# Second expert layer of a two-block network: weights as whole matrices in a ring of nine places, three of them in scratch, gate rows and features

### Which function is being tuned?

```python
def hier_moe(h, w_rg, b_rg, w_re, b_re, w_g, w_u, w_d):
    ...
    combine = jnp.einsum('nk,nke->ne', weights,
                         jax.nn.one_hot(expert_id, N_EXPERTS_2, dtype=jnp.float32)).astype(h.dtype)
    y = jnp.zeros_like(hf)
    for e in range(N_EXPERTS_2):
        act = jax.nn.silu(hf @ w_g[e]) * (hf @ w_u[e])
        y = y + combine[:, e:e + 1] * (act @ w_d[e])
    return y.reshape(B, S, D)
...
    x = x + gate1 * mixed
    h2 = rms_norm(x, norm2_g[l]) * (1 + scale2) + shift2
    y_moe = hier_moe(h2, ...)
    x = x + gate2 * y_moe
return rms_norm(x, norm_f_g)
```

### What was edited?

**Pieces and places.** A load is now one whole matrix of one expert, 2.097 MB, in one DMA. The 96 pieces go in the order of group, kind (gate, up, down) and expert through nine places, in the order 5, 4, 6, 0, 1, 2, 3, 7, 8. Places 0 to 5 are the halves of the three buffers. Place 6 lies in scratch above what the experts use, place 7 in the end of scratch and the first gate rows, place 8 in `hT` and `xn`. For that `hT` and `xn` become one tensor `hx`, `gate` and `gate2` the end of `scr`, and the mixer's scratch is carved in another order.

**When a piece goes.** The first nine go behind `attn_done` (5, 4, 6), `stream2_used` 5 (0, 1) and 6 (2, 3), `backT` 8 (7), `hs_part` and `hs_left` 16 (8). Each later one goes when the piece nine before it has been consumed, which is counted for a kind's four matrices at once. The last down set goes as four first halves and then four second halves.

**PE.** It waits for four matrices of a kind together (`landed2`), on four semaphores in turn, and for the second halves of the last set apart. The zeroing product is bf16 ones by zeros and doesn't read `hT`. `rowf`, the last norm's row, moves from `gate` to `gate2`, and its load on POOL behind `backT` 8. PE's, DVE's and ACT's loops over groups are written out.

```diff
+PLACES2 = [5, 4, 6, 0, 1, 2, 3, 7, 8]
+SETS2 = 4
+PIECES2 = [(g, kind, j) for g in range(NG2) for kind in range(3) for j in range(G2)]
+RING2 = {piece: PLACES2[i % len(PLACES2)] for i, piece in enumerate(PIECES2)}
+LAST_SET = NG2 * 3 - 1
...
+        spare = {6: scr[:, NS - 3 * SLOT_WORDS:NS - SLOT_WORDS], 7: scr[:, NS - SLOT_WORDS:NS + SLOT_WORDS], 8: hx[:, 0:2 * SLOT_WORDS]}
...
+            def consumed2(piece):
+
+                g, kind, _ = piece
+                if kind < 2:
+                    sp.wait_ge(S["e2_gateup"], 4 * g + 2 * kind + 2)
+                else:
+                    sp.wait_ge(S["e2_down"], 2 * g + 2)
+
+            def load2(i, rows_of=slice(None), late=0):
+
+                g, kind, j = piece = PIECES2[i]
+                w = A[("w_expert_gate_2", "w_expert_up_2", "w_expert_down_2")[kind]][0, g * G2 + j]
+                src, dst = long_rows(w, F2 // P if kind == 2 else KD), piece_view2(piece)
+                sp.dma_start(dst[:, rows_of, :], src[:, rows_of, :]).then_inc(S[f"ring{late + i // G2 % SETS2}"], 16)
...
+            sp.wait_ge(S["attn_done"], 1)
+            fill((5, 4, 6))
             sp.wait_ge(S["stream2_used"], 5)
-            load2(0, 0)
-            sp.wait_ge(S["attn_done"], 1)
-            load2(0, 2)
+            fill((0, 1))
             sp.wait_ge(S["stream2_used"], 6)
-            load2(0, 1)
...
+            fill((2, 3))
+            sp.wait_ge(S["backT"], 8)
+            fill((7,))
+            sp.wait_ge(S["hs_part"], 16)
+            sp.wait_ge(S["hs_left"], 16)
+            fill((8,))
+            for i in range(len(PLACES2), G2 * LAST_SET):
+                consumed2(PIECES2[i - len(PLACES2)])
+                load2(i)
+
+            half = F2 // P // 2
+            for i in range(G2 * LAST_SET, len(PIECES2)):
+                consumed2(PIECES2[i - len(PLACES2)])
+                load2(i, slice(0, half))
+            for i in range(G2 * LAST_SET, len(PIECES2)):
+                load2(i, slice(half, 2 * half), late=SETS2)
...
-                mm(PS[n][:, :], zeros[:], hT[:, 0:2, :].rearrange("p k t -> p (k t)"), start=True, stop=False)
-            pe.wait_ge(S["rank_ready"], 2)
+                mm(PS[n][:, :], zeros[:, 0:P // 2].bitcast(BF16), outer(ones[:].bitcast(BF16), 2), start=True, stop=False)
+
+            def landed2(g, kind):
+
+                turn, part = divmod(3 * g + kind, SETS2)
+                pe.wait_ge(S[f"ring{part}"], 16 * RING_USES[part] + 16 * G2 * (turn + 1))
```

More of the change, by code:

```diff
@@ L371, in two_block_network @@
         TBr = zg.rearrange("p b d -> p (b d)")[:, 0:2048].rearrange("p (h j) -> p h j", h=HEADS2)
-        rowf = gate[:, 0, :]
+        rowf = gate2[:, 0, :]
         band = BUF[2][:, 2048:4096].rearrange("p (g s t) -> p g s t", g=4, s=NB)
@@ L389, in piece_view, with piece_view2 @@
             return slot_words(piece).rearrange("p (k n) -> p k n", k=F1 // P if piece[1] == 2 else KD)
[L390 to L391 removed]
+        assert NS - 3 * SLOT_WORDS >= SPARE2, SPARE2
+        spare = {6: scr[:, NS - 3 * SLOT_WORDS:NS - SLOT_WORDS], 7: scr[:, NS - SLOT_WORDS:NS + SLOT_WORDS], 8: hx[:, 0:2 * SLOT_WORDS]}
+        def piece_view2(piece):
+            s = RING2[piece]
+            words = W[:, 2 * s * SLOT_WORDS:(2 * s + 2) * SLOT_WORDS] if s < SLOTS // 2 else spare[s]
+            return words.rearrange("p (k n) -> p k n", k=F2 // P if piece[1] == 2 else KD)
         wv = {n: BUF[s] for n, s in STREAM}
@@ new lines, in load2, with fill @@
+            def load2(i, rows_of=slice(None), late=0):
[3 more added lines that the diff above has]
+                sp.dma_start(dst[:, rows_of, :], src[:, rows_of, :]).then_inc(S[f"ring{late + i // G2 % SETS2}"], 16)
+            def fill(places):
+                for place in places:
+                    load2(PLACES2.index(place))
@@ L692, in _ @@
                                  channel_multiplier=1), S["tb_ready"])
+            pool.wait_ge(S["backT"], 8)
+            pool.dma_start(rowf, A["norm_f_g_2"].partition_broadcast(P)).then_inc(S["poolw_loaded"], 16)
         @block.scalar
@@ L826, in experts @@
                 rows_out(0)
[L827 to L835, removed]
+                for g in range(NG):
+                    body(g, last=g == NG - 1)
                 def item(i, n):
@@ L1337, in experts @@
                 over_list(L)
[L1338 to L1346, removed]
+                for g in range(NG):
+                    body(g, g % 2, first=g == 0, last=g == NG - 1)
                 combine(NG - 1).then_inc(S["over_done"], 1)
@@ L1587, in _ @@
             for n in range(4):
-                mm(PS[n][:, :], zeros[:], hT[:, 0:2, :].rearrange("p k t -> p (k t)"), start=True, stop=False)
-            pe.wait_ge(S["rank_ready"], 2)
+                mm(PS[n][:, :], zeros[:, 0:P // 2].bitcast(BF16), outer(ones[:].bitcast(BF16), 2), start=True, stop=False)
+            def landed2(g, kind):
+                turn, part = divmod(3 * g + kind, SETS2)
+                pe.wait_ge(S[f"ring{part}"], 16 * RING_USES[part] + 16 * G2 * (turn + 1))
             def gate_and_up2(g):
[L1592 to L1595, removed]
+                for kind in range(2):
+                    landed2(g, kind)
+                    for k in range(KD):
@@ L1601, in down2 @@
+                        if k % 4 == 3:
+                            m.then_inc(S["e2_gateup"], 1)
             def down2(g):
[L1603 to L1611, removed]
+                landed2(g, 2)
@@ new lines, in down2 @@
+                for c in range(F2 // P):
+                    if c == 2 and 3 * g + 2 == LAST_SET:
+                        late = SETS2 + LAST_SET % SETS2
+                        pe.wait_ge(S[f"ring{late}"], 16 * RING_USES[late] + 16 * G2)
+                    for h in range(2):
+                        for j in range(G2):
+                            m = mm(PS[6 + h][j * CAP2:(j + 1) * CAP2, :], aT[:, c, j * CAP2:(j + 1) * CAP2],
+                                   piece_view2((g, 2, j))[:, c, h * 512:(h + 1) * 512], start=(c == 0), stop=(c == F2 // P - 1))
+                    if c % 2:
+                        m.then_inc(S["e2_down"], 1)
@@ L2108, in experts @@
                 over_list(L)
[L2109 to L2117, removed]
+                for g in range(NG):
+                    body(g, g % 2, last=g == NG - 1)
                 def item(i, n):
```

55 lines of the change are left out of this document (16 added, 39 removed).

### What did one profiled run look like?

How to read it: one execution, slowest core, us unless ns; L and a number is a source line. 1 busy time by engine, 2 the same in 40 slices (tenths; PEclk the granted TensorE clock), 3 DMA queues, 4 the chain that set the end, 5 groups by cost and what they waited for, 6 DMA issues and landing times.

```text
span 1523.0 us, 21627 instructions
## 1 busy us (share of the span) xinstructions
PE 1241.4 (82%) x8940; PEld 628.8 (41%) x8940; DVE 360.9 (24%) x932; ACT 181.5 (12%) x346; POOL 95.3 (6%) x125
## 2 busy tenths in 40 slices
PE   4999889899998989989796999887675675675764
PEld 2763335555555545545446544453221221221211
DVE  1498653611111101111113153323000000000002
ACT  1210200411111111111112012021000000000001
POOL 2398000000000000000001000000000000000000
PEclk9999979999999989999998999987788877778877
DMA  9875993269999999999967324445999999999993
GB/s 338 311 281 193 395 412 139 111 262 405 419 420 420 420 420 420 420 421 419 420 255 267 151 89 168 183 182 202 421 421 421 420 422 421 422 422 422 421 422 150
DMA packets 85980, 507.59 MB, mean 333 GB/s; under 512 B 8310, under 2 KB 9558, under 8 KB 36356
## 3 DMA queue, kind: packets, MB, share of 16 engines
q1 hardware_dynamic: 84804, 502.98, 80.9%
q0 software_dynamic: 944, 3.29, 0.7%
q10 hardware_dynamic: 144, 0.07, 0.0%
HBM read 505.25 MB, written 1.06 MB: 332 GB/s over the span
## 4 chain that ended last, share of the span: by engine, by line
PE 56%; DMA 32%; DVE 8%; SPq 2%; issue 2%; ACT 1%; DVEq 0%; ACTq 0%
DMA W<-in_w_expert_down 12%; DMA W<-in_w_expert_up 10%; PE PS L1432 10%; DMA W<-in_we_up 7%; PE PS L1300 5%; PE PS L1443 5%; PE PS L1287 4%; PE PS L1501 4%; PE PS L1597 3%; PE PS L1609 3%; PE PS L936 2%; DMA W<-in_w_ada 2%; PE PS L1173 2%; PE PS L1461 2%; PE PS L1577 2%; PE PS L1562 2%
## 5 line engine op out<-in xcount | busy, mean ns | idle before, releaser
L1597 PE MATMUL PS<-W,scr 128*32 128x512 f32 x1024 | 178.3, 862 | 121.6 <-DMA W<-in_w_expert_up 61.5
L1432 PE MATMUL PS<-W,scr 128*32 128x256 f32 (+1 forms) x2752 | 191.6, 400 | 30.9 <-DMA W<-in_we_up 26.6
L2098 DVE TENSOR_TENSOR scr<-scr,PS 128x256 f32<-128x256 f32 (+1 forms) x33 | 23.5, 712 | 664.5 <-PE PS L1597 386.4
L1432 PEld LDWEIGHTS PS<-W,scr 128*32 128x32 f32 (+1 forms) x2752 | 116.0, 120 | 113.8 <-issue 64.3
L1597 PEld LDWEIGHTS PS<-W,scr 128*32 128x32 f32 x1024 | 40.8, 150 | 257.5 <-issue 112.0
L1300 PE MATMUL PS<-scr 128*128 128x512 f32 x264 | 122.1, 605 | 2.5 <-ACT scr L824 2.5
L1609 PE MATMUL PS<-W,scr 128*32 128x512 f32 x512 | 72.7, 719 | 37.5 <-DMA W<-in_w_expert_down 36.6
L1287 PE MATMUL PS<-scr 128*128 128x128 bf16 x1584 | 93.8, 219 | 0.0
L1287 PEld LDWEIGHTS PS<-scr 128*128 128x128 bf16 x1584 | 91.2, 98 | 1.5 <-issue 1.1
L1443 PE MATMUL PS<-W,scr 128*32 128x512 f32 (+1 forms) x688 | 91.1, 596 | 0.7 <-DVE scr L2101 0.7
L813 ACT COPY scr<-PS 128x512 f32<-128x512 f32 x66 | 38.7, 586 | 437.8 <-PE PS L1287 437.8
(11 more groups left out here) (410 smaller groups left out, 1172.6 us busy)
## 6 DMA issues: line engine op xcount, KB each, us to landing
W<-in_we_gate SPq DMA_DIRECT2D x64, 1024.0 KB, 19.2
W<-in_we_up SPq DMA_DIRECT2D x64, 1024.0 KB, 17.4
W<-in_we_down SPq DMA_DIRECT2D x64, 1024.0 KB, 20.7
W<-in_w_expert_gate SPq DMA_DIRECT2D x64, 1024.0 KB, 18.8
W<-in_w_expert_up SPq DMA_DIRECT2D x64, 1024.0 KB, 19.0
W<-in_w_expert_down SPq DMA_DIRECT2D x64, 1024.0 KB, 19.3
W<-in_w_ada SPq DMA_DIRECT2D x10, 4096.0 KB, 18.6
W<-in_w_in SPq DMA_DIRECT2D x5, 4096.0 KB, 13.8
```

The lines of the kernel that those rows point to most:

```text
L1432: m = mm(PS[4 + kind][at:at + size, 0:F1], hTe[:, k, at:at + size], piece_view((g, kind, j))[:, k, :], start=(k == 0), stop=(k == KD - 1))
L1597: m = mm(PS[bank][j * CAP2:(j + 1) * CAP2, :], hTe[:, k, j * CAP2:(j + 1) * CAP2], gu2[piece][:, j, kk, :], start=(k == 0), stop=(k == KD ...
```

### How fast was the old version?

| | |
|---|---|
| runs | 1518.49, 1523.02, 1522.45 us; median 1522.45 |
| profiled execution | span 1523.0 us; no other time is given for it |
| PE busy | 1241.4 us (82%), mean granted clock 0.901 |
| DVE, ACT, POOL busy | 360.9 (24%), 181.5 (12%), 95.3 us (6%) |
| DMA | 507.59 MB, mean 333 GB/s over the span |
| weights of the second expert layer | 192 DMAs of 1024 KB, 18.8 to 19.3 us from issue to landing |

### What happened to the run time?

The edit saved 0.94% of the run time.

The changed kernel takes 1509.71 us (median of 5 runs, 1502.83 to 1510.86) against 1523.02 for the kernel before (median of 5, 1518.49 to 1524.71): a ratio of 0.9906, 95% interval 0.9883 to 0.9928. It is faster, by 13.3 us in the medians. Its profiled execution is the quickest of its five, 1502.83 us with a span of 1501.0: an execution takes 1.8 us more than its span.

The account below looks back on a forecast made before the run. The second expert layer was taken to be bound by its weight stream, ending when its last byte lands. Bytes -14.9, restart +5.0, rows -6.2 and tail -1.8 took 1523.0 to 1505 us, range 1499 to 1515.

Parts of the forecast that it names:

- More bytes ahead: Second expert layer: nine places let 6.29 MB more load before the stream starts for good, 14.9 us less.
- A later restart: First reuse of a place waits for the whole first gate set, behind a half-clock gather: 5.0 us later, bounds 3.1 to 8.3.
- Rows of 16 KB: Second expert layer's weight loads: 16 KB runs raise the rate from 421.6 to 428 GB/s, 6.2 us less.
- rival of equal rate: Second expert layer's loads: rows of 16 KB move no faster than before, giving 1511 us; chance 0.27.
- Ring and hand-back: Second expert layer: places return some 10 us after landing, five others cover 24.9 us, so no pause: nothing.
- Behind the last byte: End of the second expert layer: the last half's 32 matmuls run warm, 3.64 us, 1.8 us less.
- At no cost: Written-out loop bodies, gate rows, rowf and places in scratch add no time.
- The sum: Whole kernel: last half starts at 1481.7 instead of 1497.75, 1.8 less behind it; 17.9 off 1523.0 gives 1505 us.

Follow-up runs that it names:

- the last run: The changed kernel with float32 zeroing, the last set's second halves as quarters, and seven unread products ahead of the router: 1501.73 us, ratio 0.9845.

### Why was the prediction right, and where its sizes were off?

The forecast, 17.9 us less, holds the measured 13.3 and 18.2 (the two sessions' differences of medians) in its range, and the stretch fell by 16.7 to 16.9. That the first profiles of both kernels had the slow router is luck: with one quick router among them the two stretches would have been some 3 us further apart or closer together. By its steps:

- **More bytes ahead, -14.9.** Right. The loads went at the moments named, and two of the three matrices held back cost 9.6 us (expected 9.8); three are 14.7 by that.
- **A later restart, +5.0.** Right, and for the reasons given: +4.6 (107.9 against 103.35). The 32 gate matmuls that now have to be done too cost 3.4, the slower gather 1.7, and the gather began 0.5 sooner after the issue of `w_out`. The gather began at 0.50 and had 1.00 by 1036, so that it took 4.51 us, between its cold and warm bounds of 5.7 and 2.84. With the bf16 zeroing it took 4.5 to 5.2 us in all seven profiles that were read for it, with the float32 one 2.84 in every one.
- **Rows of 16 KB, -6.2.** Right: 427 to 428 GB/s, and halving the rows cost 5.8. Two rows, at a DMA share of 1.01 to 1.02, were enough to draw the line to a third length. The rival of equal rate falls with this: rows of 16 KB went as single packets, and faster than those of 8 KB. The table of the Trainium skill (DMA: Bandwidth & Descriptors, section SWDGE vs HWDGE vs iDMA) that calls a packet 4096 B or less by preference stands there with what GpSimd builds for its own DMAs. The prediction read it as a rule for these loads, which SP issues; their trace does not bear that out (37,857 packets of 8 KB or more).
- **Ring and hand-back, nothing.** Right with nine places; with six, where cover is about as long as the matmuls on a set, it is 2.6 us in each set.
- **Behind the last byte, -1.8.** Right: 3.68 instead of 5.47. The rest ahead of it, put at 0.9 to 2.4 us, was 1.69: PE's work behind the up set is nearly as late as the last byte, which is why finer pieces there gave 1.5 and no more.
- **At no cost.** Right but for a little: written out alone, 580.8 against 580.0, and 8 more packets of code.
- **The sum.** Its weak term is the stream's own time: from restart to the last half 432.3 us instead of the 3.75 + 426.6 that it added up. Of these 1.9 us the rate explains 0.5 (427.5 instead of 428 over 174 MB). Most of the rest lies at the stream's end, which the prediction took over from the kernel before within its 3.75. Windows of the last 6 us ahead of the last half, the kernel before, then the change:

```profile
1491.75:1497.75 6.00, 0.19 (x4) 0.00 (x0) 0.00 (x0) 0.00 (x0) 0.00 (x0) 0.74 0.70 289
```
```profile
1471.91:1477.91 6.00, 3.64 (x33) 1.13 (x33) 0.57 (x2) 0.00 (x0) 0.00 (x0) 1.00 0.49 203
```

The DMA engines have less to do there, share 0.49 instead of 0.70, and move 0.5 MB less, which is 1.2 us at 421 GB/s. The second profiles of both kernels show 298 and 209; the kernel before with its loops written out shows 239, so part of this varies, and its cause is open. Then 0.4 us was won back at the restart, and 0.3 more than forecast came behind the last byte (from the last half's first matmul to the end 23.1 us instead of 25.25): 17.9 - 1.9 + 0.4 + 0.3 = 16.7.

- **The time of an execution** was taken to be the span. It is 1.8 us more, so a sum made against a span of 1523.0 stood for 1506.9 and not 1505. And it was made against one execution, where a place outside the change, the router, moves the end by some 3 us from one execution to the next (577.2 and 580.0 in the kernel before); the start of the program may do as much (last section).

### What carries over to other kernels?

When a stage is bound by its weights, count three things apart: the bytes that can be fetched before it begins, the moment from which the stream never pauses, and the bytes per row. For a ring, compare what the places outside the set in work hold in stream time with how long that set keeps its own, landing of the next load included; in the two rings tried, the one well above it cost nothing and the one below it paid in every set. And look at what a shortened product does to the clock of what follows: here 4.4 us saved on TensorE, in a place where it waits anyway, made the next step 1.7 us longer, on the path.

### What did the runs show of the hardware?

The granted clock differs between executions of one program in places that follow a rest of TensorE. One is the router, above. Another lies right at the start: the 48 products of the first modulation take 10.60 us in three of twelve profiles, 12.29 in two and 13.30 to 13.56 in seven. The chain of waits in the change's profile and in that of the last run, and windows of the same two, in the same order:

```profile
30.44 10.60 PE PS L1027 x48
```
```profile
30.26 13.56 PE PS L1028 x48
```
```profile
30.00:34.00 4.00, 3.56 (x17) 3.00 (x18) 1.64 (x4) 0.00 (x0) 0.00 (x0) 1.00 1.06 389
```
```profile
30.00:34.00 4.00, 3.74 (x9) 3.05 (x10) 1.47 (x4) 0.00 (x0) 0.00 (x0) 0.50 1.06 389
```

The clock is 1.00 in the one and 0.50 in the other, with the same work beside it. Whether these 3 us reach the end is not shown: `w_out` went at 937.66, 941.70 and 944.32 in the three profiles with 10.60, and at 942.99 to 945.74 in the seven with over 13. The rest of the spread of some 8 us between executions, also ahead of the second expert layer, was not traced. It is why single executions of this kernel can't be compared to 0.3%, and why stretches of the trace can, with the router's time beside them.
